# A streaming encoder layer on eight cores: order of the first loads, of the first roundings and of the sample's value product

### What does this kernel compute?

```python
h = rmsnorm(x, g_mix_pre)
qkvu = jnp.einsum("btd,de->bte", h, w_in)          # 1024 -> q, k, v, u of 512 each
attn, pool, state = mixer(q, k, v, u)              # prompt: band attention over own + 8 earlier chunks
mix = jnp.einsum("bte,ed->btd", jnp.concatenate([attn, pool], axis=-1), w_out)
x = x + rmsnorm(mix, g_mix_post)
hf = jnp.einsum("btd,df->btf", rmsnorm(x, g_ff_pre), w_ff1)
ff = jnp.einsum("btf,fd->btd", jnp.square(jax.nn.relu(hf)), w_ff2)
x = x + rmsnorm(ff, g_ff_post)
gate = jax.nn.sigmoid(jnp.einsum("btd,de->bte", x, w_ple_gate))
x = x + rmsnorm(gate * jnp.einsum("btp,pd->btd", p, w_ple), g_ple_post)
```

```python
kb = jnp.concatenate([cache_k.astype(k.dtype), k], axis=1)[:, None]
vb = jnp.concatenate([cache_v.astype(v.dtype), v], axis=1)[:, None]
pr = jax.nn.softmax(s, axis=-1).astype(vb.dtype)
return jnp.einsum("bnqhk,bnkhd->bnqhd", pr, vb)
```

### Which lines change?

The sample's 16 products with cached values (4 tiles by 4 pairs of heads) now come ahead of the one with its own values, so the first of them opens the accumulator and the own one closes it. TensorE waits for the first weight half and the first piece of x, and then does two more products of ones. The second half of the first weight tile is loaded ahead of x's second slice; the second tile of value weights (k = 2 and 3) comes in two halves with a semaphore of its own for the first, each followed by its slice of x. For k = 1 ScalarE rounds the weights ahead of x, and for k = 1 and above VectorE makes the weights' remainder ahead of x's. For k = 2 and 3 x still comes whole, but is rounded in two pieces, and TensorE takes two of the five tiles on the first piece.

```diff
--- before.py
+++ after.py
@@ -73,10 +73,10 @@
 G_PRE, G_FF, G_MIX_POST, G_FF_POST, G_PLE_POST, G_POOL = range(6)
 POST = (G_MIX_POST, G_FF_POST, G_PLE_POST)
 
-FIRST_TILES, FIRST_KS = 2, 2
+FIRST_TILES, FIRST_KS, PIECE_KS = 2, 2, 4
 FIRST_X = C_KEYS + FIRST_TILES * P
 
-WARM_UP = 9
+WARM_UP, LANDED_WARM = 9, 2
 
 PIECES = ((0, 1), (1, 2), (2, 4), (4, 6), (6, 8))
 
@@ -264,7 +264,7 @@
             return ctx.enter_context(nc.semaphore(name))
 
         x_in = [sem(f"x_in{k}") for k in range(KT)]
-        first_half_in, first_x_in, x_first = sem("first_half_in"), [sem(f"first_x_in{k}") for k in range(FIRST_KS)], sem("x_first")
+        first_half_in, third_half_in, first_x_in, x_first = sem("first_half_in"), sem("third_half_in"), [sem(f"first_x_in{k}") for k in range(FIRST_KS)], sem("x_first")
         raw_in = [sem(f"raw_in{s}") for s in range(SLOTS)]
         vec_in, pool_w_in, inv_in, state_in = sem("vec_in"), sem("pool_w_in"), sem("inv_in"), sem("state_in")
         bias_in, bias_s_sem = [sem("bias_in0"), sem("bias_in1")], sem("bias_s_in")
@@ -390,13 +390,21 @@
                 sp.dma_start(k_new[j, :, OWN_P:OWN_P + DEC], kt[:, j, KEYS:ALL_KEYS]).then_inc(k_out, 16)
 
 
-            sp.dma_start(v_raw[0][:, 0:D_ATTN], w_stream[W_V, :, 0:D_ATTN]).then_inc(first_half_in, 16)
+            def load_value_half(i, h, landed):
+                half = slice(D_ATTN * h, D_ATTN * (h + 1))
+                sp.dma_start(v_raw[i][:, half], w_stream[W_V + i, :, half]).then_inc(landed, 16)
+
+            load_value_half(0, 0, first_half_in)
             load_first_x(0)
             load_rest_of_x(0)
+            load_value_half(0, 1, raw_in[slot_of(W_V)])
             load_first_x(1)
-            sp.dma_start(v_raw[0][:, D_ATTN:2 * D_ATTN], w_stream[W_V, :, D_ATTN:2 * D_ATTN]).then_inc(raw_in[0], 16)
             load_rest_of_x(1)
-            for i in range(1, 4):
+            load_value_half(1, 0, third_half_in)
+            load_x(2)
+            load_value_half(1, 1, raw_in[slot_of(W_V + 1)])
+            load_x(3)
+            for i in range(2, 4):
                 load(i)
                 load_x(2 * i)
                 load_x(2 * i + 1)
@@ -491,6 +499,10 @@
             for _ in range(WARM_UP):
                 pe.matmul(ps[:, 7, 0:P], ones[:, :], ones[:, :], start=True, stop=True)
             pe.wait_ge(const_made, 5)
+            pe.wait_ge(first_half_in, 16)
+            pe.wait_ge(first_x_in[0], 16)
+            for _ in range(LANDED_WARM):
+                pe.matmul(ps[:, 7, 0:P], ones[:, :], ones[:, :], start=True, stop=True)
             for k in range(KT):
                 if k == KT - 1:
 
@@ -508,7 +520,7 @@
 
                 pe.wait_ge(wv_high if k else wv_first_high, max(k, 1))
                 t0 = 0
-                if k < FIRST_KS:
+                if k < PIECE_KS:
                     t0 = FIRST_TILES
                     pe.wait_ge(x_first, k + 1)
                     for t in range(t0):
@@ -641,17 +653,16 @@
 
             def sample_weigh():
 
-                pe.wait_ge(own_turned, PAIRS)
                 pe.wait_ge(heads_put, PAIRS - 1)
-                pe.wait_ge(vs_put, 1)
-                pe.matmul(ps[:, 5, 0:P], pts[:, CACHE:CACHE + P], vs[:, :], start=True, stop=False, skip_group_check=True)
                 pe.wait_ge(ts_put, 1)
                 pe.wait_ge(vc_in, 16)
                 for i in range(S_TILES - 1):
                     for j in range(PAIRS):
-                        mm = pe.matmul(ps[quarter_rows(j), 5, 0:P], pts[:, P * i + DEC * j:P * i + DEC * (j + 1)], vc[:, i, P * j:P * (j + 1)],
-                                       start=False, stop=(i == S_TILES - 2), skip_group_check=True)
-                mm.then_inc(pvs_mm, 1)
+                        pe.matmul(ps[quarter_rows(j), 5, 0:P], pts[:, P * i + DEC * j:P * i + DEC * (j + 1)], vc[:, i, P * j:P * (j + 1)],
+                                  start=(i == 0), stop=False, skip_group_check=True)
+                pe.wait_ge(own_turned, PAIRS)
+                pe.wait_ge(vs_put, 1)
+                pe.matmul(ps[:, 5, 0:P], pts[:, CACHE:CACHE + P], vs[:, :], start=False, stop=True, skip_group_check=True).then_inc(pvs_mm, 1)
 
             def sample_back():
                 pe.wait_ge(weighed_put, 1)
@@ -874,19 +885,18 @@
                 r = W_V + k // 2
                 half = slice(D_ATTN * (k % 2), D_ATTN * (k % 2 + 1))
                 def split_values():
-                    act.wait_ge(raw_in[slot_of(r)], 16)
+                    act.wait_ge(third_half_in if k == 2 else raw_in[slot_of(r)], 16)
                     copy(w_part[slot_of(r) + 1][:, half], v_raw[k // 2][:, half]).then_inc(wv_high, 1)
 
-                if k > 1:
+                if k:
                     split_values()
                 lo = 0
-                if k < FIRST_KS:
+                if k < PIECE_KS:
                     lo = FIRST_X
-                    act.wait_ge(first_x_in[k], 16)
+                    act.wait_ge(first_x_in[k] if k < FIRST_KS else x_in[k], 16)
                     times(xs[:, k, 0, 0:lo], x_raw[:, k, 0:lo], vec[:, G_PRE, k:k + 1]).then_inc(x_first, 1)
-                if k == 1:
-                    split_values()
-                act.wait_ge(x_in[k], 16)
+                if not FIRST_KS <= k < PIECE_KS:
+                    act.wait_ge(x_in[k], 16)
                 times(xs[:, k, 0, lo:XC], x_raw[:, k, lo:XC], vec[:, G_PRE, k:k + 1]).then_inc(x_high, 1)
 
                 if k >= 2:
@@ -1049,17 +1059,18 @@
                     dve.wait_ge(first_half_in, 16)
                     dve.tensor_copy(w_part[s + 1][:, 0:D_ATTN], v_raw[0][:, 0:D_ATTN]).then_inc(wv_first_high, 1)
                     dve.wait_ge(vec_in, 16)
-                if k < FIRST_KS:
+                if k:
+                    split_values()
+                if k < PIECE_KS:
                     lo = FIRST_X
                     dve.wait_ge(x_first, k + 1)
                     gained_low(xs[:, k, 1, 0:lo], x_raw[:, k, 0:lo], vec[:, G_PRE, k:k + 1], xs[:, k, 0, 0:lo]).then_inc(x_first_low, 1)
+                if k == 0:
                     split_values()
                 dve.wait_ge(x_in[k], 16)
                 dve.tensor_scalar(xg_s[:, k, :], x_raw[:, k, C_SAMPLE:XC], vec[:, G_PRE, k:k + 1], 1.0, ALU.mult, ALU.mult).then_inc(sample_gained, 1)
                 dve.wait_ge(x_high, k + 1)
                 gained_low(xs[:, k, 1, lo:XC], x_raw[:, k, lo:XC], vec[:, G_PRE, k:k + 1], xs[:, k, 0, lo:XC]).then_inc(x_low, 1)
-                if k >= FIRST_KS:
-                    split_values()
                 if k:
                     dve.wait_ge(x_sq, k)
                     dve.wait_ge(ss_sum, k)
```

### What did one profiled run look like?

The page is one execution under the profiler, slowest core; times in us unless marked ns, Lnnn a source line. Parts: engine busy times, 40 slices in busy tenths (PEclk is TensorE's granted clock), DMA queues, the critical chain, the costliest instruction groups (busy, mean ns, idle before and its releaser), DMA issues.

```text
span 261.1 us, 4856 instructions; the slowest of 8 cores (259.6 to 261.1 us)
## 1 busy us (share of the span) xinstructions
PE 254.7 (98%) x2087; PEld 241.1 (92%) x2087; DVE 87.2 (33%) x195; ACT 66.8 (26%) x130; POOL 25.6 (10%) x43
## 2 busy tenths in 40 slices
PE   7999999999999999999999999999999999999993
PEld 6678889999989988999999999999999999999992
DVE  2589781025642526029143000000000000026554
ACT  3698370013432353412112000000000000014142
POOL 3154000003800000200700000000000000000000
PEclk9999999999999999999999999999999999999999
DMA  6999999887554949999999999999999995000002
GB/s 135 260 319 297 288 268 315 252 219 227 119 132 156 242 82 315 311 343 331 325 348 316 307 321 317 349 330 330 325 311 321 347 330 204 3 0 0 3 0 83
DMA packets 21956, 61.87 MB, mean 237 GB/s; under 512 B 4112, under 2 KB 6672, under 8 KB 21680
## 3 DMA queue, kind: packets, MB, share of 16 engines
q1 hardware_dynamic: 21648, 61.41, 75.7%
q10 hardware_dynamic: 288, 0.16, 0.2%
HBM read 60.30 MB, written 1.26 MB: 236 GB/s over the span
## 4 chain that ended last, share of the span: by engine, by line
PE 94%; DMA 2%; DVE 2%; issue 0%; SPq 0%; ACT 0%; DVEq 0%
PE ps L679 33%; PE ps L817 22%; PE ps L561 6%; PE ps L465 4%; PE ps L467 4%; PE ps L466 4%; PE ps L524 3%; PE ps L528 3%; PE ps L531 3%; DMA x_raw<-x_t 2%; PE ps L590 2%; PE ps L620 2%; PE ps L605 2%; PE ps L739 1%; PE ps L486 1%; PE ps L745 1%
## 5 line engine op out<-in xcount | busy, mean ns | idle before, releaser
L679 PE MATMUL ps<-xg,w_raw 128*128 128x132 f32 x592 | 70.6, 276 | 0.0
L679 PEld LDWEIGHTS ps<-xg,w_raw 128*128 128x128 f32 x592 | 68.5, 190 | 0.1
L817 PE MATMUL ps<-hid,w_raw 128*128 128x132 f32 x512 | 61.2, 276 | 0.0
L817 PEld LDWEIGHTS ps<-hid,w_raw 128*128 128x128 f32 x512 | 59.3, 190 | 0.0
L1242 DVE SCALAR_TENSOR_TENSOR hr<-ps,rf 128x264 f32<-128x264 f32 x16 | 6.7, 430 | 73.0 <-PE ps L679 72.5
L994 ACT ACTIVATE hid<-hr 128x264 f32<-128x264 f32 x16 | 6.6, 423 | 74.9 <-DVE hr L1242 74.9
L465 PE MATMUL ps<-xs,w_part 128*128 128x336 f32 x64 | 21.2, 331 | 0.0
L467 PE MATMUL ps<-xs,w_part 128*128 128x336 f32 x64 | 20.2, 316 | 0.0
L466 PE MATMUL ps<-xs,w_part 128*128 128x336 f32 x64 | 20.2, 316 | 0.0
L561 PE MATMUL ps<-xg_own,w_raw 128*128 128x132 f32 (+1 forms) x128 | 16.3, 289 | 0.0
L561 PEld LDWEIGHTS ps<-xg_own,w_raw 128*128 128x128 f32 x128 | 16.2, 190 | 0.0
(11 more groups left out here) (148 smaller groups left out, 269.6 us busy)
## 6 DMA issues: line engine op xcount, KB each, us to landing
w_raw<-w_stream SPq DMA_DIRECT2D x94, 512.0 KB, 15.6
bias<-bias_p SPq DMA_DIRECT2D x8, 320.0 KB, 4.3
x_raw<-x_t SPq DMA_DIRECT2D x6, 346.0 KB, 10.7
v_raw<-w_stream SPq DMA_DIRECT2D x3, 512.0 KB, 9.9
kc<-cache_k SPq DMA_DIRECT2D x1, 1024.0 KB, 9.2
vc<-cache_v SPq DMA_DIRECT2D x1, 1024.0 KB, 12.3
xa<-x_t SPq DMA_DIRECT2D x1, 528.0 KB, 14.5
v_raw<-w_stream SPq DMA_DIRECT2D x2, 256.0 KB, 5.3
```

What stands on the lines that cost most here:

```text
L679: mm = pe.matmul(out, w[:, k, :], right(k), start=(first and k == ks[0]), stop=(last and k == ks[-1]), skip_group_check=shared)
L817: mm = pe.matmul(out_at(1, m), w[:, k, :], hid[:, KT * c + k, :], start=(opens and k == 0), stop=(closes and k == KT - 1), skip_group_chec ...
```

### How long did it take before?

| | |
|---|---|
| time, median of 3 executions | 262.99 us (262.72 to 264.3) |
| time of the profiled execution | 263.12 us |
| its span on the slowest core | 261.1 us (the cores: 259.6 to 261.1 us) |
| TensorE products busy | 254.7 us, 98% of the span |
| VectorE, ScalarE, GpSimd busy | 87.2, 66.8, 25.6 us |
| TensorE busy from 10.3 to 40 us | 29.67 of 29.70 us |
| TensorE busy from 98.6 to 101 us | 2.32 of 2.40 us |
| granted TensorE clock in these stretches | 1.00 |
| chain that ended last | PE 94%, DMA 2%, DVE 2% |

### What did the forecast say?

The prediction took TensorE to bound the kernel, its products busy for 98% of the span. With 0 for the start and 0.15 us off at the sample, 262.99 - 0.15 gave some 262.8 us, between 262.0 and 263.7.

### What happened to the run time?

Run time stayed within half a per cent, down by 0.39%.

The kernel after takes 262.34 us, the median of 20 executions, against 263.34 us for the kernel before in the same comparison: ratio 0.9961, 95% interval 0.9942 to 0.9979. That is about 1.0 us faster, 0.4%. The prediction's time of 262.8 us was meant against 262.99 us; its range of 262.0 to 263.7 us holds the result, but it forecast a gain of 0.15 us, and the measured one is six to seven times that.

The account below looks back on a forecast made before the run.

Parts of the forecast that it names:

- zero for the start: Start of the kernel: loads, roundings and products of ones together gain 0 us, give or take 0.3 us.
- TensorE was busy for all but 0.03 us from 10.3 to 40 us: Value products: earlier weight halves, new rounding order and split x for k = 2 and 3 fill no gap.
- ScalarE's extra cost of rounding a slice in two pieces: Slices k = 2 and 3: about 0.3 us of fixed cost to ScalarE and VectorE in each, with room for it.
- The sample: Sample's value products: cached ones can start at 100.83 us instead of 101.01 us, so about 0.15 us come off.
- what is gained stays on the path: Behind the sample's products: nothing in this stage waits for more than TensorE, so the 0.15 us stay.
- The two products of ones: Start: up to 0.85 us from about 4.75 us may delay first real products some 0.15 us, taken up by idle time.
- The load of the rest of x's first slice: Start: this load stands third in the queue before and after, so the change doesn't bring it forward.
- danger: Start: second weight half shares DMA engines with the load opening the main stream, landing it up to 1 us later: 263.9 us.

### Why was the prediction right in direction and too small in size?

**Main cause.** The change makes the kernel about 1.0 us faster (ratio 0.9961, interval 0.9942 to 0.9979), and the larger part of it comes from the first 14 us. With only the start's changes (loads, roundings, ones) the kernel took 262.61 us against 263.38 us before (0.9974, interval 0.9963 to 0.9986); with everything, 262.25 us on the same chip, so the sample's new order gave the other 0.36 us.

The time is that of the slowest of eight cores. The value products go through eight slices of the model's width, k = 0 to 7, and how late a core reaches k = 3 is nearly all that sets it apart from the others at the end: within a profile the eight spans follow the eight starts of k = 3 with a correlation of 0.88 before and of 0.94 or more in the nine other profiles. In most profiles the core that was latest at k = 3 was one where TensorE had waited at k = 2 for x's slice 2: core 5 before (0.83 us), core 6 next to it (1.16 us), core 6 after (0.63 us), and the latest core in six of the eight experiments (0.43 to 1.22 us). The change works on this wait twice. The slice is behind half a weight tile instead of a whole one, and ScalarE begins on it 0.5 us earlier (11.84 against 12.33 us, means of the profiles with and without halves). And TensorE needs only its first 276 columns rounded, so it resumes 0.67 us behind ScalarE's start instead of 1.02 us, in every core that waited. Rounding slices 2 and 3 whole again put the 1.02 us back and lifted the time from 262.25 to 262.84 us. With nothing but the second weight tile loaded in halves the time went from 263.43 to 262.91 us, with an interval from 0.9959 to 1.0001.

This wait is not all of the start. In the profile before, the slowest core, 261.1 us, was core 0, which waited only 0.18 us at k = 2: it reached k = 1 at 10.31 us where the mean of the cores was 9.67 us. Nor can the parts be added up. Taken out of the whole change one at a time, the sample's order cost 0.36 us, the rounding in pieces 0.59 us, the halves 0.4 us and the ones 0.7 us (the last two against the kernel after on other chips, where the kernel before took the same time to 0.1 us), together some 2 us of a gain of 1.1 us. So how the start's 0.7 to 0.8 us divide between its parts stays open.

**The prediction's zero for the start: wrong, and the step that failed.** The prediction counted 0 for the start. It said that TensorE was busy for all but 0.03 us from 10.3 to 40 us, so that earlier weights and finer rounding had no gap to fill; it allowed 0.3 us either way, and the start gave 0.7 to 0.8 us. That the time still lay in the stated range is due to the range's width. Two things were wrong with this. First, it was a reading of one core. In the same trace cores 5 and 6 waited 0.83 and 1.16 us at 12.2 to 14.2 us. Second, even in core 0 the busy time hid a wait. Its timeline has these rows:

```profile
13.07 0.88 ACT L859 ACTIVATE xs<-x_raw,vec 128x692 fp32r<-128x692 f32 x1 [0.31 <-DMA x_raw<-x_t]
...
13.21 0.86 PE L531 MATMUL ps<-w_part,xs 128*128 128x512 f32 x3
...
14.06 0.30 PEld L524 LDWEIGHTS ps<-w_part,xs 128*128 128x128 f32 x2 [0.42 <-issue]
14.09 0.47 PE L524 MATMUL ps<-w_part,xs 128*128 128x512 f32 x1
```

From 13.21 to 14.09 us are 0.88 us for three products whose steady distance in this stage is 3 x 0.2335 = 0.70 us: 0.18 us lost, where the products' row ends at 14.07 us and leaves no idle time in the account. ScalarE's start lies 1.02 us ahead of the next product, as in every core of this trace whose wait shows, and that tells what it was waiting for. On busy time, the Trainium skill, Perfetto Trace Analysis, Identifying the Most-Contended Engine, says that the matmuls' busy share is no good measure of how close one is to roofline, and to take the share of peak FLOPs and the busy share of the weight loads. The trace agrees: TensorE's weight loads show 0.42 us idle here, where its products show 0.02 us at most. The prediction also put ScalarE's extra cost of rounding a slice in two pieces at 0.3 us; it was 1.06 - 0.87 = 0.19 us.

**The sample: right mechanism, half the size.** The prediction took 0.15 us off, by the earlier start of the cached products. The whole stage got shorter by 9.70 - 9.43 = 0.27 us in every profile with the new order, and the time fell by 0.36 us from the start alone to the whole. The step that was mis-sized is what follows that start. Before, core 0 has:

```profile
99.85 1.07 PE L679 MATMUL ps<-mix,w_raw 128*128 128x132 f32 x8
...
103.44 0.71 PE L605 MATMUL ps<-ident,prob 128*128 128x128 f32 x5
```

From the eight products ahead of the sample's to its first one it is 101.01 - 99.85 = 1.16 us before and 100.90 - 99.83 = 1.07 us after. This is the term that the prediction had, and it gave 0.09 us: TensorE's loads began at 100.87 us where it said 100.83 us, and still idled 0.17 us ahead of that, against 0.28 us before. The sample's products took 1.43 us to the next weights' product before (0.42 us for the own one, 1.01 us for the cached ones) and 1.33 us after (100.90 to 102.23 us), and the eight products behind them take 0.91 us to the next transpose instead of 1.00 us. These 0.10 and 0.09 us the prediction did not have; why they came is not shown. That what is gained stays on the path was right: the way from head 6's transpose to the end is as long as before, to 0.1 us.

**The two products of ones: right alone, open beside the rest.** The prediction said that they fill idle time and may push the first real products back by 0.15 us. On the mean of the cores the first real product starts at 5.56 instead of 5.50 us; over all ten profiles it is 5.60 us with the ones (5.48 to 5.70) and 5.41 us without (5.33 to 5.50). Alone they gave a ratio of 1.0002. But with only the ones taken out of the whole change the kernel took 263.02 us, at an unchanged mean core, so whether they take something off the slowest core beside the other parts is open.

**The load of the rest of x's first slice: right.** The prediction said that this load, third in the queue before and after, would not come earlier, and named as a danger that the second weight half, now directly behind it, could make it land up to 1 us later. On the mean of the cores it landed at 6.42 us before and 6.41 us after, and k = 1 starts at 9.56 us after, 9.67 us before.

### What carries over to other kernels?

When the time is that of the slowest of several cores, ask each core's trace for its waits on landings before calling a stage full: the cores scatter, and a change that only shortens a wait of some cores can move the time by more than it moves the mean. Test a TensorE that looks full by the distance between its products' starts against the steady distance, and by its weight loads' idle time, not by its busy share. Where an engine waits for the rounding of a slice that has just landed, hand over the first piece: here it took the way from ScalarE's start to TensorE's next product from 1.02 to 0.67 us.

### What was not expected of the hardware?

The landings of one and the same load scatter between cores of one execution by 2 to 3 us: x's slice 2 landed at 11.32 to 13.21 us before and at 10.37 to 13.34 us after, and ScalarE began on it at 11.34 to 13.23 us and at 10.52 to 13.36 us.

Some cores run their first real products at about half speed though the granted clock is recorded as 1.00: in core 1 before, from 5 to 8 us, the pair at 5.22 us took 0.99 us to the next group where the same pair takes 0.54 us in core 2.

```profile
5.00:8.00 3.00, 2.67 (x8) 1.72 (x7) 1.41 (x4) 0.81 (x3) 0.01 (x1) 1.00 0.95 287
```

The columns are the stretch, its length, busy time (and instructions) of PE, PEld, DVE, ACT and POOL, the granted clock, the DMA share and GB/s. Two products of ones ahead of it don't remove this: in after it is core 6, whose pair at 5.71 us took 0.99 us to the next. The first of the pair takes longer in either core (0.56 us in core 1, 0.31 us in core 2); the products behind it start 0.43 us apart in core 1 before (5.78, 6.21, 6.64 us), 1.8 times the steady 0.2335 us. I take this for the lower of TensorE's two levels, 1.2 GHz; the granted clock as recorded, 1.00, doesn't tell it, the distance between starts does.
